# Retention moved inside RWKV's inverses and chunk chain, with the output projection, the first loads and the experts' transposes reordered

## The edit

Retention is cut into single steps that stand between RWKV's inverses and chunks on TensorE, VectorE and ScalarE; DeltaNet's norm goes there too. The output projection has three weight slots of its own, in memory that is free by then, and begins with DeltaNet's and retention's columns while RWKV is being normed; the updates of RWKV's sample states go between its products. At the start the second weight load is issued ahead of the constants and the router weights, and TensorE waits for these in the low-rank products and no longer before the projection. In the experts VectorE transposes the gated hidden values in 32 x 32 blocks, right after each product, in place of TensorE's transposes and ScalarE's copies; the down weights are laid out to match.

```diff
--- before.py
+++ after.py
-WOUT_LOADS = [(0, 384), (384, 768), (768, 1024)]
+WOUT_LOADS = [(0, 320), (320, 704), (704, 1024)]
 AB_LOAD = 7
-MIX_LOADS = len(WIN_LOADS) + len(WOUT_LOADS)
+RW_K, RT_KS = (3, 4, 5), (6, 7)
...
+        out_slot = [work[:, 9 * NT:9 * NT + KD * 320], R.rearrange("p a b c d -> p (a b c d)"), wslot[0]]
...
             def lora(l):
+                if l == 0:
+                    pe.wait_ge(inputs, 32)
                 wait(pe, lora_loaded, l, 2)
                 wait(pe, lora_ok, l, 0)
...
             def out_projection(l):
-                ahead = []
-                def go_ahead(t):
-                    wait(pe, rec_ok, l, 0)
-                    ahead.append(fill(pe, l, "out", t, 0))
-                    out_products(l, t, 0, ahead[t][0], range(6))
-                go_ahead(0)
-                wait(pe, rtO_ok, l, 1)
-                means(l, range(6, 8))
-                go_ahead(1)
-                variances(l, 2, range(6, 8))
-                go_ahead(2)
-                wait(pe, cat_ok, l, 0)
+                ahead = {}
+                first, rest = [0, 1, 2], [*RT_KS, *RW_K]
+                def go_ahead(t, c, ks):
+                    ahead[t, c] = fill(pe, l, "out", t, c)
+                    out_products(l, t, c, ahead[t, c][0], ks)
+                wait(pe, dnn_ok, l, 0)
+                go_ahead(0, 0, first)
+                go_ahead(1, 0, first)
+                sample_state(l, 1, 0)
+                go_ahead(2, 0, first)
+                variances(l, 2, RW_K)
+                wait(pe, rtn_ok, l, 0)
+                go_ahead(0, 1, first + list(RT_KS))
                 for t in range(3):
-                    out_products(l, t, 0, ahead[t][0], range(6, KD)).then_inc(ahead[t][1], 1)
-                for c in range(1, len(WOUT_LOADS)):
-                    for t in range(3):
-                        bank, full = fill(pe, l, "out", t, c)
-                        out_products(l, t, c, bank, range(KD)).then_inc(full, 1)
+                    out_products(l, t, 0, ahead[t, 0][0], RT_KS)
+                wait(pe, rec_ok, l, 0)
+                for t in range(3):
+                    out_products(l, t, 0, ahead[t, 0][0], RW_K).then_inc(ahead[t, 0][1], 1)
+                out_products(l, 0, 1, ahead[0, 1][0], RW_K).then_inc(ahead[0, 1][1], 1)
+                sample_state(l, 1, 1)
+                for t in range(1, 3):
+                    bank, full = fill(pe, l, "out", t, 1)
+                    out_products(l, t, 1, bank, first + rest).then_inc(full, 1)
+                sample_state(l, 1, 2)
+                for t in range(3):
+                    bank, full = fill(pe, l, "out", t, 2)
+                    out_products(l, t, 2, bank, first + rest).then_inc(full, 1)
...
+                if job:
+                    pe.wait_ge(up_ok, 6 * job)
...
                         elif k == 0 and job:
-                            pe.wait_ge(hid_t_ok, 6 * job)
+                            pe.wait_ge(up_ok, 6 * job)
...
-            def hidden_transposes(job, half, g, bank):
-                pe.wait_ge(up_ok, 6 * job + 3 * half + g + 1)
-                for c in range(HALVES[half]):
-                    i = nc.tensor.transpose(banks[bank][:, c * P:(c + 1) * P], hid_e[:, g, c * P:(c + 1) * P], ident)
-                i.then_inc(hid_t_full, 1)
...
                 up(job, 0)
-                def beside(k):
-                    if k == 2:
-                        if job:
-                            pe.wait_ge(y_ready, 3 * job)
-                        for g in range(2):
-                            hidden_transposes(job, 0, g, Y_BANKS[g])
-                    if k == 5:
-                        pe.wait_ge(hid_t_ok, 6 * job + 1)
-                        hidden_transposes(job, 0, 2, Y_BANKS[0])
-                up(job, 1, beside)
+                up(job, 1)
+                if job:
+                    pe.wait_ge(y_ready, 3 * job)
                 pe.wait_ge(hid_t_ok, 6 * job + 3)
                 for p in range(PAIRS):
                     if p == 8:
                         pe.wait_ge(hid_t_ok, 6 * job + 6)
                     down_pair(job, p)
-                    if p == 2:
-                        for g in range(GROUPS):
-                            hidden_transposes(job, 1, g, g)
-                        if e < N_EXP - 1:
-                            turn(job + 1)
+                    if p == 2 and e < N_EXP - 1:
+                        turn(job + 1)
...
-                if l == 0:
-                    pe.wait_ge(inputs, 32)
                 project(l, {14: [lora, rw_prepare], 18: [rw_bonus], 25: [dn_sums], 26: [dn_cumulate], 27: [dn_prepare]})
...
-                sample_states(l, 0)
+                for p in range(3):
+                    sample_state(l, 0, p)
                 rw_naturals(l, 2)
-                inverses(l, 1)
+                inverses(l, 1, {1: [lambda: rt_rotated(l)], 3: [lambda: variances(l, 0, range(3))]})
+                rt_weights(l, (0, 1))
                 chunk_inputs(l, 1, 0)
+                rt_naturals(l)
+                rt_weights(l, (2, 3))
                 chunk_inputs(l, 1, 1)
-                for c in range(4):
-                    chunk_reads(l, 1, c)
-                    chunk_outputs(l, 1, c)
-                    if c == 1:
-                        chunk_inputs(l, 1, 2)
-                sample_chunks(l, 1)
-                retention(l)
+                rt_sample_weights(l)
+                def outputs_and_cross():
+                    rt_outputs(l)
+                    rt_crossed(l)
+                chunk_outputs(l, 1, 0)
+                chunk_reads(l, 1, 1)
+                chunk_outputs(l, 1, 1, lambda: rt_prompt_state(l))
+                chunk_inputs(l, 1, 2)
+                chunk_reads(l, 1, 2)
+                chunk_outputs(l, 1, 2, outputs_and_cross)
+                chunk_reads(l, 1, 3)
+                def rt_means():
+                    wait(pe, rtO_ok, l, 1)
+                    means(l, RT_KS)
+                chunk_outputs(l, 1, 3, rt_means)
+                def rt_rest():
+                    rt_sample_state(l)
+                    variances(l, 1, RT_KS)
+                sample_chunks(l, 1, rt_rest)
+                outputs_of_group(pe, l, 1)
+                wait(pe, Os_ok, l, 1)
+                means(l, RW_K)
                 out_projection(l)
...
             def residual(l):
+                sample_decays(l, 1)
+                sample_state(l, 1, 0)
                 for c in range(len(WOUT_LOADS) - 1):
                     for t in range(3):
+                        if (t, c) == (1, 1):
+                            sample_state(l, 1, 1)
                         add_columns(l, t, c)
                     V.engine_nop().then_inc(out_ok.sem, 1)
+                sample_state(l, 1, 2)
...
                     dve.wait_ge(up_silu, 6 * job + 3 * half + g + 1)
                     tt(hid_e[:, g, 0:n], hid_e[:, g, 0:n], banks[3 + g][:, 0:n], MUL).then_inc(up_ok, 1)
+                    dve.wait_ge(up_ok, 6 * job + 3 * half + g + 1)
+                    b0, nb = 4 * HALVES[0] * half, 4 * HALVES[half]
+                    V.transpose(hid_t[:, b0:b0 + nb, GROUP * g:GROUP * (g + 1)],
+                                hid_e[:, g, 0:n].rearrange("p (a b) -> p a b", b=GROUP)).then_inc(hid_t_ok, 1)
...
-                sample_states(l, 0)
-                inverses(l, 1)
+                sample_decays(l, 0)
+                for p in range(3):
+                    sample_state(l, 0, p)
+                inverses(l, 1, {1: [lambda: rt_turned(l), lambda: dn_squared(l)], 2: [lambda: rt_rotate(l)]})
                 copy_av(l, 0)
+                rt_masked(l, (0, 1))
                 copy_av(l, 1)
-                for c in range(4):
-                    chunk_reads(l, 1, c)
-                    chunk_outputs(l, 1, c)
-                    if c == 1:
-                        copy_av(l, 2)
+                rt_masked(l, (2, 3))
+                rt_sample_masked(l)
+                chunk_outputs(l, 1, 0)
+                chunk_reads(l, 1, 1)
+                chunk_outputs(l, 1, 1)
+                copy_av(l, 2)
+                dn_normed(l)
+                chunk_reads(l, 1, 2)
+                chunk_outputs(l, 1, 2)
+                rt_summed(l)
+                chunk_reads(l, 1, 3)
+                chunk_outputs(l, 1, 3)
+                deviations(l, RT_KS)
+                rt_state(l)
                 sample_chunks(l, 1)
-                retention(l)
-                retention_norms(l)
+                rw_deviations(l)
+                rt_normed(l)
+                rw_normed(l)
                 residual(l)
...
+                    if job or half:
+                        act.wait_ge(hid_t_ok, 6 * job + 3 * half + g - 2)
                     A(hid_e[:, g, 0:n], banks[g][:, 0:n], ACT.Silu).then_inc(up_silu, 1)
...
-                    if l == 0 and i == 0:
+                    if l == 0 and i == 1:
```

(154 more changed lines are left out.)

76 lines of the change are left out of this document (32 added, 44 removed).

## The program it belongs to

```python
for l in range(DEPTH):                                   # 2 layers
    z = rmsnorm(x, ln_mix[l]) @ w_in[l]                  # 3756 columns
    zdn, zrw, zrt = split(z)
    o_dn, s_dn = gated_delta(zdn)       # 6 heads x 64, chunks of 64, inverse per chunk, RMS norm, gate
    o_rw, s_rw = rwkv7(zrw)             # 6 heads x 64, here also in chunks with inverses, GroupNorm, gate
    o_rt, s_rt = retention(zrt)         # 4 heads, dk 32, dv 64, rotary, decay masks, GroupNorm, gate
    x = x + concat(o_dn, o_rw, o_rt) @ w_out[l]          # 1024 x 1024
    h = rmsnorm(x, ln_ffn[l])
    x = x + (swiglu(h, 2816 hidden) if l == 0 else top2_of_8_experts(h, 3584 hidden each))
y = rmsnorm(x, ln_final)
```

## Baseline

| what | value |
|---|---|
| measured time, median (range) of 3 runs | 2018.45 us (2012.02 to 2022.93) |
| profiled execution: its time, its span | 2013.31 us, 2011.7 us |
| mean granted TensorE clock of the span | 0.938 |
| busy share: PE, DVE, ACT, POOL | 94%, 22%, 13%, 5% |
| chain that ended last: PE, DVE, DMA | 90%, 4%, 2% |
| 0 to 25 us: PE busy | 5.74 us |
| 250 to 300 us: PE, DVE busy, clock | 47.03 us, 24.86 us, 0.88 |
| 300 to 350 us: PE, DVE busy, clock | 39.58 us, 28.07 us, 0.60 |
| 950 to 1000 us: PE, DVE busy, clock | 41.48 us, 27.02 us, 0.60 |
| 1200 to 1600 us: PE, DVE busy; DMA share, rate | 400.00 us, 22.49 us; 0.99, 402 GB/s |
| 1960 to 1970 us: PE busy; DMA share | 10.00 us; 0.01 |

### One profiled run, no edit

One profiled execution on the slowest core, in us unless ns is written; L12 is line 12 of the kernel. 1 busy time (PEld: TensorE's weight loads), 2 busy tenths in 40 slices (PEclk: granted clock), 3 DMA queues, 4 the chain that ended last, 5 costly groups with the idle time before them and its releaser, 6 DMA issues.

```text
span 2011.7 us, 38829 instructions
## 1 busy us (share of the span) xinstructions
PE 1887.4 (94%) x17944; PEld 1028.1 (51%) x17944; DVE 441.5 (22%) x957; ACT 261.5 (13%) x600; POOL 97.6 (5%) x121
## 2 busy tenths in 40 slices
PE   6999898999999899989898999999999999999993
PEld 4687684576666567768454333333333333333331
DVE  2435545200000342554522000000000000000012
ACT  1332212100000133220210000000010000000000
POOL 0000104000000000010300000000000000000000
PEclk8999786999999899978696999999999999999997
DMA  5320002233331333000229999999999999999981
GB/s 200 119 98 2 13 26 92 110 165 125 129 153 64 105 108 99 2 20 19 87 104 366 376 400 410 394 408 403 393 411 389 406 400 413 391 407 399 410 349 57
DMA packets 64729, 453.78 MB, mean 226 GB/s; under 512 B 8176, under 2 KB 35120, under 8 KB 40112
## 3 DMA queue, kind: packets, MB, share of 16 engines
q1 hardware_dynamic: 58624, 431.17, 54.0%
q0 software_dynamic: 5520, 19.89, 2.7%
q10 hardware_dynamic: 416, 0.16, 0.0%
HBM read 441.21 MB, written 9.99 MB: 224 GB/s over the span
## 4 chain that ended last, share of the span: by engine, by line
PE 90%; DVE 4%; DMA 2%; POOL 1%; issue 1%; ACT 1%; SPq 0%; DVEq 0%; POOLq 0%; ACTq 0%
PE bank L511 87%; DVE ring L1256 2%; PE bank L515 1%; POOL ring L519 1%; PE bank L1138 1%; DMA rt_w<-router_dram 1%; DMA work<-hn_rows,slot_token 1%; DVE work L1259 0%; DVE work L1256 0%; DVE ring L1306 0%; DMA ring<-ffn_dram 0%; DVE hT L1256 0%; DMA work<-y_rows,token_row 0%; DMA X<-x_in_dram 0%; DVE X L1256 0%
## 5 line engine op out<-in xcount | busy, mean ns | idle before, releaser
L511 PE MATMUL bank<-ring,hT 128*32 128x384 f32 (+3 forms) x6432 | 675.3, 538 | 0.9 <-DVE hT L1256 0.7
L511 PEld LDWEIGHTS bank<-ring,hT 128*32 128x32 f32 (+1 forms) x6432 | 245.3, 113 | 423.2 <-issue 401.6
L511 PE MATMUL bank<-hT,ring 128*128 128x288 f32 (+1 forms) x1664 | 419.7, 413 | 9.6 <-DMA rt_w<-router_dram 7.2
L511 PE MATMUL bank<-ring,work 128*32 128x512 f32 (+4 forms) x3168 | 390.6, 569 | 0.0
L511 PEld LDWEIGHTS bank<-hT,ring 128*128 128x128 f32 (+1 forms) x1664 | 317.4, 192 | 112.7 <-issue 15.9
L1256 DVE TENSOR_TENSOR work<-work,bank 128x384 f32<-128x384 f32 (+2 forms) x142 | 79.6, 561 | 809.5 <-ACT work L2181 550.7
L511 PEld LDWEIGHTS bank<-ring,work 128*32 128x32 f32 (+3 forms) x3168 | 129.8, 116 | 237.9 <-issue 234.8
L511 PE MATMUL bank<-ring 64*64 64x64 f32 (+10 forms) x1152 | 90.8, 320 | 20.7 <-POOLq L2388 7.7
L1967 ACT ACTIVATE ring<-bank 128x32 f32<-128x32 f32 (+7 forms) x142 | 41.0, 333 | 314.9 <-PE bank L511 264.6
L2181 ACT ACTIVATE work<-bank 128x512 f32<-128x512 f32 (+1 forms) x48 | 26.1, 544 | 420.1 <-PE bank L511 420.1
L511 PEld LDWEIGHTS bank<-ring 64*64 64x64 f32 (+6 forms) x1152 | 57.8, 159 | 43.9 <-POOLq L2388 17.9
(11 more groups left out here) (232 smaller groups left out, 1036.3 us busy)
## 6 DMA issues: line engine op xcount, KB each, us to landing
ring<-moe_dram SPq DMA_DIRECT2D x168, 2048.0 KB, 10.8
ring<-ffn_dram SPq DMA_DIRECT2D x22, 1536.0 KB, 12.8
ring<-w_in_dram SPq DMA_DIRECT2D x18, 1536.0 KB, 6.7
ring<-w_out_dram SPq DMA_DIRECT2D x4, 1536.0 KB, 6.6
ring<-w_in_dram SPq DMA_DIRECT2D x2, 1152.0 KB, 5.5
ring<-w_out_dram SPq DMA_DIRECT2D x2, 1024.0 KB, 5.0
C<-consts_dram SPq DMA_DIRECT2D x1, 1912.5 KB, 14.6
SS<-dn_state_dram POOLq DMA_DIRECT2D x2, 768.0 KB, 9.6
```

The costliest lines, as they stand in the source:

```text
L511: return nc.tensor.matmul(out, lhsT, rhs, start=start, stop=stop, skip_group_check=True)
```

## On the chip

The kernel now needs 3.4% less time.

The changed kernel took 1950.37 us (median of 4 runs, 1944.79 to 1953.75), the kernel before beside it 2017.90 us: ratio 0.9664, 95% interval 0.9628 to 0.9699, 67.5 us less. In a second set of runs it came to 1958.09 us beside 2017.75 us, ratio 0.9706 (0.9679 to 0.9733), 59.7 us less.

What follows compares the result with a forecast made beforehand. The prediction took TensorE to bound the kernel nearly everywhere the change acts. Start 6, layers 28 and experts 12 us sum to 46 us off 2018.45, so 1972 us, range 1948 to 1996.

Steps and rivals of the forecast that it cites:

- Start: First projection: its 7.21 us wait for the router weights goes; ScalarE still waits for the constants, so 6 us gained.
- Experts: Experts: TensorE's transposes of the hidden values, 2.74 us per expert, go to VectorE; 12 of 22 us counted.
- the mechanism: Experts: TensorE sets the pace while loads run ahead, so moving its 2.74 us of transposes per expert to VectorE saves time.
- the discount: Experts: only 12 of 22 us counted, because of the DMA's limit and VectorE's transposes delaying products.
- The first: Experts: DMA is 99% busy at 402 GB/s, so a faster TensorE soon meets it.
- The second reason: Experts: VectorE's transposes delay the products that free banks between an expert's halves, perhaps 0.8 us.
- Layers: Retention, in two layers: net gain about 14 us a layer, 28 us in all, after giving back 8 to 10 us.
- the first term: Layers, last RWKV outputs to first output products: 45.7 us shrink to RWKV's norm alone, an estimated 20 to 25 us.
- The part ahead: Layers, ahead of the first output products: only RWKV's norm stands there afterwards, an estimated 20 to 25 us.
- The second term: Layers, chunk chain with TensorE already 94% busy: moved products, masks and sums give back 8 to 10 us.

## Review

### Why the prediction was right, and where its terms were off

The main cause of the measured outcome, 59.7 to 67.5 us off some 2018 us, is that TensorE, which has 91% of the chain that ended last, lost work and waits in three places: 23.9 us in the experts, about 27 us in the two layers' stretch from RWKV's inverses to the output projection, 6.7 us at the start. 1972 us was forecast, from 6 us at the start, 28 us in the layers and 12 us in the experts, within 1948 to 1996 us; 1950.37 and 1958.09 us were measured, the first only 2 us inside the range.

**Start: right.** 6 us were counted for dropping the wait for the router weights, 6.7 us came: the first projection began at 17.03 instead of 23.75 us, and the constants that now land later held nobody up on TensorE. This rests on the trace alone; the new order of the first loads was not run by itself.

**Experts: the mechanism right, the discount wrong.** The forecast saw that TensorE's transposes, 2.74 us an expert, are on the path, but cut 22 us to 12 for two reasons. The first was that the DMA, 99% busy at 402 GB/s, would soon be the limit. A share of 0.99 was no ceiling: the same loads ran at 411 GB/s after the change, and at 420 to 427 GB/s with some 18 us of TensorE's products left out of every expert. Only there did TensorE begin to wait for weights, 84 us in all, and six experts took 106.8 us each; an expert took 112.0 us before and takes 109.15 us now. So the limit is real, but this change stayed 2.3 us an expert short of it. The DMA page of the Trainium skill, "DMA: Bandwidth & Descriptors", section "Where 436 GB/s comes from", gives 435 GB/s as the ceiling of the path into the on-chip memory and 425 GB/s as measured. The 420 to 427 GB/s here agree with the measured figure. The same section of the Trainium skill says that about 358 GB/s from HBM bind such loads; with the one core that runs here they did not.

The second reason was a delay, put at 0.8 us without a row to size it, where VectorE's transposes hold up the products that free banks between an expert's halves. None shows: an expert got 2.88 us shorter, a little more than the 2.74 us of its transposes. With 21 transposes put back on TensorE and all else as changed, an expert took 111.45 us and the kernel 1978.95 us, beside 2022.32 us of the kernel before. That shows that 2.3 of the 2.9 us are TensorE's own time, not the copies or the handovers that went with it; the other 0.6 us stays open. The "VectorE: DVE Perf Modes" page of the Trainium skill, section "The three transpose paths", says that VectorE transposes in 32 x 32 blocks only. The weights laid out to match are what makes that enough here, and 128 x 512 float32 values took VectorE 0.71 us beside a TensorE that never waited for it.

**Layers: the net right, by luck, for both terms were too small.** Per layer, about 23 us were forecast off the part behind RWKV's chain, 8 to 10 us were given back inside the chain, and 14 us were left. By the traces the part behind it shrank by 37.8 us in layer 0 (92.4 to 54.6 us) and 35.4 us in layer 1 (91.7 to 56.3 us), and inverses and chain grew by 19.9 and 22.7 us. Over four profiles of the changed code the net is 13.4 us a layer: the two errors cancel.

The step that failed in the first term took the gain from the 45.7 us ahead of the output projection alone, and left the 46.7 us of the projection as they were. The part ahead went as forecast: RWKV's norm, estimated at 20 to 25 us, took 19.4 us in layer 0 and 21.1 us in layer 1. But the output products that run under it also leave less of the projection behind it, 35.2 us in either layer, some 12 us less, which the sum did not count. With the products held back until the norm was done, the part behind the chain took 68.3 and 68.4 us, 12 to 14 us more, and the kernel 1980.91 us.

The second term, what was moved into the chain, cost more than twice the forecast. In layer 0, TensorE idled 3.4 us in the inverses and chain before and 3.2 us after, so the moved work filled no idle time on balance: its 20.1 us of busy time made the stretch 19.9 us longer. It still pays. With retention's steps put back behind the chain, they took 30.2 and 35.6 us there, at a clock of 0.63 and 0.50, while inverses and chain got only 17.3 and 20.2 us shorter and the norm and projection 4.5 and 5.7 us; the kernel took 1975.26 us.

The two parts gain separately: with both undone the kernel took 2000.67 us, 43 to 47 us above the changed kernel, and the single costs add up to 43 us, each with 5 to 7 us of noise to either side. The layers gained only some 27 us against the kernel before. By the traces the kernel with both undone is 11 us slower in the two stretches than the kernel before, which had part of the projection under retention's norm; that this overlap is the reason was read from the code and not run alone. Nor were DeltaNet's norm inside the inverses and the sample states between the output products.

### What to carry to other kernels

Before a saving is discounted because another engine is "99% busy", look at whether the pacing engine ever waits for it: here the trace showed no wait of TensorE for expert weights, so its saved time came back; only with the loads at 420 GB/s did it begin to wait. When dense products can begin on finished parts of their input, put them under the latency of the last part's norm. Work moved into a stretch that is already 94% busy should be priced as added, not as free, and moved only if it is slower where it stands now.

### What was not expected of the hardware

The clock that TensorE is granted in RWKV's chunk chain differs from one execution to the next with unchanged instructions, and this is most of what separates profiles of the same layer code. The last two chunks and the sample chunks of layer 0 (some 364 matrix products, most of 64 x 64 or smaller) are in four kernels the same. Windows, in this order: the changed kernel, its repetition, the one with transposes put back in the experts, the one with fewer up products:

```profile
285.01:313.02 28.01, 27.11 (x364) 21.65 (x365) 8.75 (x24) 3.78 (x9) 0.00 (x0) 0.65 0.01 2
```

```profile
290.79:319.04 28.25, 27.35 (x364) 22.30 (x365) 8.75 (x24) 3.77 (x9) 0.00 (x0) 0.65 0.01 2
```

```profile
285.19:319.97 34.78, 33.88 (x364) 28.29 (x365) 8.84 (x24) 3.77 (x9) 0.00 (x0) 0.50 0.01 2
```

```profile
285.76:310.64 24.88, 23.98 (x365) 19.22 (x366) 8.75 (x24) 3.79 (x9) 0.00 (x0) 0.75 0.01 2
```

These are 24.88 to 34.78 us for the same work, as the clock stood at its lower level, 1.2 GHz, for the whole stretch (0.50) or half of it (0.75). In the 43 us just ahead, with the inverses and the first chunks, the clock was 0.97 to 1.00 in all of them. So a difference of some 10 us between two single profiles shows nothing for a stage that holds this chain; the gain of the layers is told here from four profiles of the changed code, whose stretch from RWKV's naturals to the end of layer 0's output projection took 125.2, 127.7, 136.2 and 122.7 us (in layer 1: 129.2, 132.5, 134.1 and 125.5 us), against 143.1 and 141.9 us before. Their mean, 129.1 us, is 13.4 us a layer below that of before. The kernel before has one profile only here, so its own spread is not in this number.
